# First panel by K halves, activations ahead of weights, and norm 1's squares by token row

### Which function is being tuned?

```python
def rms_norm(x, g):
    xf = x.astype(jnp.float32)
    y = xf * lax.rsqrt(jnp.mean(xf * xf, axis=-1, keepdims=True) + EPS)
    return (y * g.astype(jnp.float32)).astype(x.dtype)

def first_block(x, ...):
    h = rms_norm(x, norm1_g[l])
    proj = h @ w_in[l]            # 1024 x 2048: q, k, v, u
    q, k, v, u = ...
    q = rms_norm(q, q_norm_g[l])
    k = rms_norm(k, k_norm_g[l])
    a = neighbourhood_attention(q, k, v, rpb[l])
    p = multiscale_pool(u, w_pool[l], pool_scale[l])
    x = x + jnp.concatenate([a, p], axis=-1) @ w_out[l]
    h2 = rms_norm(x, norm2_g[l])
    x = x + (jax.nn.silu(h2 @ w_gate[l]) * (h2 @ w_up[l])) @ w_down[l]
    return x

def reference(x, ...):
    x = first_block(x, ...)
    return second_block(x, ...)   # attention, convolution, gates, feed-forward, final norm
```

### Which lines change?

The first panel's two blocks are loaded, rounded and subtracted in halves of the contraction (512 rows each), the first halves ahead of the second half of x. The second half of x is loaded before the second halves of the weights, and TensorE turns it after the first block's first half. ScalarE makes the first panel's high parts in 128x512 pieces between the activations. The low part h_lo of norm 1 is computed from the transposed chunk in PSUM instead of its copy xT, so the bank is released by h_lo. The squares of x are taken from x as loaded, a row per token, with ScalarE's accumulator; VectorE writes each tile's 128 sums on a diagonal, and the matmul with ones sums and spreads them. Before, eight squared chunks of xT were added one by one.

```diff
@@ SyncE
             load_x(0)
-            for n in range(2):
-                load(IN1 + n, n % 2, [cols(w_in[0], n * 256), cols(w_in[0], n * 256 + P)])
+            load_first(0, first_landed)
+            load_x(1)
+            load_first(KC // 2, w_landed[0])
+            load(IN1 + 1, 1, [cols(w_in[0], 256), cols(w_in[0], 256 + P)])
+            def load_first(k0, signals):
+                for m in range(2):
+                    sp.dma_start(
+                        w_stage[:, 0, m * HALF + k0 * P:m * HALF + k0 * P + FIRST].rearrange("p (k c) -> p k c", c=P),
+                        cols(w_in[0][k0 * P:k0 * P + FIRST, :], m * P).rearrange("(k p) c -> p k c", p=P))\
+                      .then_inc(signals[m], 16)
@@ GpSimd
-            for n in range(5):
+            for half, (signal, done) in enumerate(((first_hi, first_lo), (w_hi_ready, w_lo_ready))):
+                for m in range(2):
+                    pool.wait_ge(signal, m + 1)
+                    c = slice(m * HALF + half * FIRST, m * HALF + (half + 1) * FIRST)
+                    pool.tensor_tensor(w_lo[:, 0, c], w_stage[:, 0, c], low_of(w_hi[:, 0, c]),
+                                       ALU.subtract).then_inc(done, 1)
+            for n in range(1, 5):
                 low_part(n, n % 2)
@@ ScalarE
             for m in range(KC):
                 act.wait_ge(x_ready, m + 1)
                 act.activation(chunk(h_hi, m), chunk(xT, m), ACT.Copy, scale=col("norm1", m)).then_inc(x_scaled, 1)
                 if m < 2:
-                    high_part(0, 0, m)
+                    first_high(0, m, first_landed, first_hi)
+                if m in (4, 5):
+                    first_high(1, m - 4, w_landed[0], w_hi_ready)
             high_part(1, 1, 0)
             high_part(1, 1, 1)
-            for m in range(KC):
-                act.activation(chunk(sq_start, m), chunk(xT, m), ACT.Square).then_inc(x_squared, 1)
+            for t in range(NT):
+                for e in range(2):
+                    act.wait_ge(x_landed[e][t], 16)
+                act.activation(sq_start[:, t, :], x_in[:, t, :], ACT.Square,
+                               accum_out=x_sq[:, t:t + 1]).then_inc(x_squared, 1)
@@ VectorE
-            for m in range(KC):
-                dve.wait_ge(x_turned, m + 1)
-                dve.tensor_copy(chunk(xT, m), ps[:, m % 4, :]).then_inc(x_ready, 1)
-                if m:
-                    x_low(0, m - 1, "norm1")
-            x_low(0, KC - 1, "norm1")
-            for m in range(KC):
-                add_squares(0, m, chunk(sq_start, m))
+            def x_low_of_bank(m):
+                dve.wait_ge(x_scaled, m + 1)
+                dve.scalar_tensor_tensor(chunk(h_lo, m), ps[:, m % 4, :], col("norm1", m),
+                                         low_of(chunk(h_hi, m)), ALU.mult, ALU.subtract)\
+                   .then_inc(h_ready, 1)
+            for half in range(2):
+                x_take(4 * half)
+                for m in range(4 * half, 4 * half + 3):
+                    x_take(m + 1)
+                    x_low_of_bank(m)
+                x_low_of_bank(4 * half + 3)
+            for t in range(NT):
+                dve.wait_ge(x_squared, t + 1)
+                dve.tensor_scalar(sq_sum[:, t * P:(t + 1) * P], ident[:, :], x_sq[:, t:t + 1], None,
+                                  ALU.mult).then_inc(sq_added, 1)
@@ TensorE
-            for m in range(KC):
+            def turn_x(m):
                 if m >= 4:
-                    pe.wait_ge(x_ready, m - 3)
+                    pe.wait_ge(h_ready, m - 3)
...
+            for m in range(KC // 2):
+                turn_x(m)
...
             for m in range(2):
-                open_block(0, m)
+                pe.wait_ge(first_lo, m + 1)
                 for k in range(KC // 2):
                     pe.wait_ge(h_ready, k + 1)
                     step(0, (m,), k, H, k == 0, False, banks=-1)
+                if m == 0:
+                    for c in range(KC // 2, KC):
+                        turn_x(c)
+            for m in range(2):
+                open_block(0, m)
             for k in range(KC // 2, KC):
                 pe.wait_ge(h_ready, k + 1)
                 step(0, (0, 1), k, H, False, k == KC - 1, banks=-1)
-            pe.wait_ge(x_ready, KC)
             block(1, 0)
```

More of the change, by code:

```diff
@@ L107, in two_blocks @@
         vec_rows = sb("vec_rows", [P, 3, P])
+        x_sq = sb("x_sq", [P, NT])
         mid = sb("mid", [P, 14400])
@@ L153, in two_blocks @@
         v_t = u_pad
-        sq_start = mid[:, 6144:10240]
+        sq_start = mid[:, 6144:10240].rearrange("p (t d) -> p t d", t=NT)
         BR = 256
@@ L180, in two_blocks @@
         x_landed = [[sem(f"x_landed{t}{e}") for t in range(NT)] for e in range(2)]
+        first_landed = [sem(f"first_landed{m}") for m in range(2)]
+        first_hi = sem("first_hi")
+        first_lo = sem("first_lo")
         norm1_landed = sem("norm1_landed")
@@ L281, in ffn_plan, with squares_before @@
             return plan
+        def squares_before(r):
+            return NT + KC * (r - 1) if r else 0
+        FIRST = HALF // 2
         LAG = 3
@@ L379, in load @@
                 for m, src in enumerate(srcs):
-                    if static(n) and (n, m) == (0, 1):
-                        load_x(1)
                     if not static(n) or n >= 2:
@@ L478, in _ @@
             pool.memset(bias_in_edge[:, :, :], 0.0).then_inc(bias_cleared, 1)
-            for n in range(5):
+            for half, (signal, done) in enumerate(((first_hi, first_lo), (w_hi_ready, w_lo_ready))):
[5 more added lines that the diff above has]
+            for n in range(1, 5):
                 low_part(n, n % 2)
             pool.wait_ge(bias_landed, 16 * 2 * 16)
-            pool.wait_ge(sq_added, KC)
+            pool.wait_ge(sq_added, NT)
             for h in range(HEADS):
@@ L554, in norm_chunk @@
                 if r or m >= 2:
-                    wait_apart(sq_added, KC * r + m - 1)
+                    wait_apart(sq_added, squares_before(r) + m - 1)
                 act.activation(sq[:, par, :], chunk(xT, m), ACT.Square).then_inc(x_squared, 1)
@@ L566, in _, with first_high @@
             act.wait_ge(norm1_ready, 1)
+            def first_high(half, m, signal, done):
+                act.wait_ge(signal[m], 16)
+                c = slice(m * HALF + half * FIRST, m * HALF + (half + 1) * FIRST)
+                act.activation(w_hi[:, 0, c], w_stage[:, 0, c], ACT.Copy).then_inc(done, 1)
             for m in range(KC):
@@ L778, in add_squares @@
             def add_squares(r, m, squares):
-                dve.wait_ge(x_squared, KC * r + m + 1)
+                dve.wait_ge(x_squared, squares_before(r) + m + 1)
                 if not static(m) or m:
-                    dve.wait_ge(sq_added, KC * r + m)
-                dve.wait_ge(sum_cleared, r + 1)
+                    dve.wait_ge(sq_added, squares_before(r) + m)
+                dve.wait_ge(sum_cleared, r)
                 dve.tensor_tensor(sq_sum[:, :], sq_sum[:, :], squares, ALU.add).then_inc(sq_added, 1)
@@ L800, in norm_factor, with x_take @@
                 dve.wait_ge(rs_ready, r + 1)
-            dve.memset(sq_sum[:, :], 0.0).then_inc(sum_cleared, 1)
             dve.wait_ge(norm1_turned, 1)
             dve.tensor_copy(vec[:, 0:KC], ps[:, 5, 0:KC]).then_inc(norm1_ready, 1)
-            for m in range(KC):
+            def x_take(m):
                 dve.wait_ge(x_turned, m + 1)
                 dve.tensor_copy(chunk(xT, m), ps[:, m % 4, :]).then_inc(x_ready, 1)
-                if m:
-                    x_low(0, m - 1, "norm1")
-            x_low(0, KC - 1, "norm1")
-            for m in range(KC):
-                add_squares(0, m, chunk(sq_start, m))
+            def x_low_of_bank(m):
[13 more added lines that the diff above has]
+                                  ALU.mult).then_inc(sq_added, 1)
             dve.wait_ge(vec_turned, 1)
@@ L1180, in norm_sum @@
             def norm_sum(r):
-                pe.wait_ge(sq_added, KC * (r + 1))
+                pe.wait_ge(sq_added, squares_before(r + 1))
                 pe.matmul(ps[:, 4, :], ones[:, :], sq_sum[:, :], start=True, stop=True).then_inc(norm_summed, 1)
@@ L1418, in _ @@
             pe.wait_ge(evacuated, 2 * PANELS)
-            pe.wait_ge(sq_added, 5 * KC)
+            pe.wait_ge(sq_added, squares_before(5))
             for t in range(NT):
```

### What did one profiled run look like?

How to read it: one execution, slowest core, us unless ns; L and a number is a source line. 1 busy time by engine, 2 the same in 40 slices (tenths; PEclk the granted TensorE clock), 3 DMA queues, 4 the chain that set the end, 5 groups by cost and what they waited for, 6 DMA issues and landing times.

```text
span 1273.6 us, 16633 instructions
## 1 busy us (share of the span) xinstructions
PE 1245.7 (98%) x5568; PEld 1005.8 (79%) x5568; DVE 626.7 (49%) x856; ACT 504.1 (40%) x728; POOL 552.7 (43%) x311
## 2 busy tenths in 40 slices
PE   7899999999999999999999999999999999999997
PEld 5677778888888888888777777788888888888876
DVE  6598655432133313375475522256577336632654
ACT  5244534543123222254454444444455224422444
POOL 5283123444444344455322355555345534444441
PEclk9999999999999999999999999999999999999999
DMA  6742113332333233234211223343233333333211
GB/s 187 96 130 90 34 34 100 99 98 79 105 98 99 83 116 95 67 103 116 83 34 42 59 68 88 91 132 116 83 99 99 100 99 99 99 99 96 78 57 67
DMA packets 219505, 115.14 MB, mean 90 GB/s; under 512 B 4195, under 2 KB 217921, under 8 KB 219457
## 3 DMA queue, kind: packets, MB, share of 16 engines
q1 hardware_dynamic: 219441, 114.50, 31.6%
q10 hardware_dynamic: 16, 0.00, 0.0%
HBM read 112.39 MB, written 2.10 MB: 90 GB/s over the span
## 4 chain that ended last, share of the span: by engine, by line
issue 42%; PE 32%; POOL 19%; DMA 2%; SPq 2%; DVE 1%; ACT 1%; POOLq 1%; DVEq 0%; ACTq 0%
PE ps L1153 32%; POOL w_lo L463 19%; DMA w_stage<-in_w_in 2%; SPq L429 1%; POOL mid L456 0%; DVE h_lo L788 0%; SPq L375 0%; POOLq L519 0%; ACT w_hi L543 0%; POOLq L461 0%; DVE xT L807 0%; DVE mid L1140 0%; ACT h_hi L569 0%; DVE mid L1009 0%; PE ps L1421 0%
## 5 line engine op out<-in xcount | busy, mean ns | idle before, releaser
L463 POOL TENSOR_TENSOR w_lo<-w_stage,w_hi 128x1024 fp32r<-128x1024 f32 x218 | 534.5, 2462 | 694.6 <-ACT w_hi L543 694.5
L1153 PE MATMUL ps<-h_hi,w_hi 128*128 128x512 f32 x1104 | 437.9, 397 | 3.2 <-DVE h_lo L788 1.9
L1153 PE MATMUL ps<-h_hi,w_lo 128*128 128x512 f32 x1104 | 430.2, 390 | 0.0
L1153 PE MATMUL ps<-h_lo,w_hi 128*128 128x512 f32 x1104 | 430.1, 390 | 0.0
L543 ACT ACTIVATE w_hi<-w_stage 128x1024 fp32r<-128x1024 f32 x218 | 227.0, 1056 | 365.6 <-PE ps L1153 356.6
L1153 PEld LDWEIGHTS ps<-h_hi,w_hi 128*128 128x128 f32 x1104 | 207.5, 188 | 57.4 <-issue 12.4
L1153 PEld LDWEIGHTS ps<-h_lo,w_hi 128*128 128x128 f32 x1104 | 207.6, 188 | 43.9 <-issue 2.2
L1153 PEld LDWEIGHTS ps<-h_hi,w_lo 128*128 128x128 f32 x1104 | 207.4, 188 | 43.4
L1153 PE MATMUL ps<-g_hi,w_hi 128*128 128x512 f32 x544 | 212.1, 390 | 4.8 <-DVE g_lo L1074 2.9
L1153 PE MATMUL ps<-g_lo,w_hi 128*128 128x512 f32 x544 | 211.7, 389 | 0.0
L1153 PE MATMUL ps<-g_hi,w_lo 128*128 128x512 f32 x544 | 211.7, 389 | 0.0
(11 more groups left out here) (141 smaller groups left out, 751.8 us busy)
## 6 DMA issues: line engine op xcount, KB each, us to landing
w_stage<-in_w_up SPq DMA_DIRECT2D x66, 512.0 KB, 3.8
w_stage<-in_w_in SPq DMA_DIRECT2D x50, 512.0 KB, 3.9
w_stage<-in_w_down SPq DMA_DIRECT2D x32, 512.0 KB, 3.6
w_stage<-in_w_gate SPq DMA_DIRECT2D x22, 512.0 KB, 3.8
w_stage<-in_w_out SPq DMA_DIRECT2D x16, 512.0 KB, 3.5
w_stage<-in_w_down SPq DMA_DIRECT2D x16, 384.0 KB, 3.0
mid<-in_x SPq DMA_DIRECT2D x8, 256.0 KB, 6.2
w_stage<-in_w_attn_branch SPq DMA_DIRECT2D x8, 256.0 KB, 2.7
```

The costliest lines, as they stand in the source:

```text
L463: pool.tensor_tensor(w_lo[:, s, c], w_stage[:, s, c], low_of(w_hi[:, s, c]), ALU.subtract).then_inc(w_lo_ready, 1)
L1153: ins = pe.matmul(bank(par if banks is None else banks, m), a, b, start=first and i == 0, stop=last and i == 2)
```

### What were the times without the change?

| | us |
|---|---|
| median of 3 runs | 1278.41 |
| lowest and highest run | 1275.68, 1279.85 |
| span of the profiled execution | 1273.6 |
| TensorE matmul busy | 1245.7 (98%) |
| VectorE busy | 626.7 (49%) |
| ScalarE busy | 504.1 (40%) |
| GpSimd busy | 552.7 (43%) |

### What was expected?

TensorE bounds the opening; its 10 us lead is then limited by the weights behind SyncE's bias loads. Queue shift 3.9 plus slack 1.5 leaves 5.4 us: 1278.4 - 5.4 = 1273.0 us, range 1268.0 to 1277.0.

### Faster or slower?

The edit hardly moved the run time (-0.36%).

| | before | changed |
|---|---|---|
| median, us | 1278.24 (8 runs) | 1273.72 (8 runs) |
| lowest and highest, us | 1275.68, 1280.09 | 1266.80, 1279.24 |
| ratio, 95% interval | | 0.9964, 0.9947 to 0.9981 |
| span of the profiled execution, us | 1273.6 | 1270.8 (its own time 1272.55) |
| TensorE, VectorE, ScalarE, GpSimd busy, us | 1245.7, 626.7, 504.1, 552.7 | 1244.5, 614.0, 503.6, 551.2 |

The kernel is 4.5 us faster (1278.24 - 1273.72), a little under the forecast 5.4. The interval allows 2.4 to 6.8 us, and the runs of the changed kernel spread wider than those of the kernel before: three of the eight (1276.88, 1277.32 and 1279.24 us) took as long as it does. Busy time hardly tells where the gain is: VectorE lost 12.7 us of work, of which 4.45 us had held TensorE. The opening does.

A forecast was written before the change was run, and what follows sets the result against it.

The forecast's parts named there:

- the forecast 5.4: Whole kernel: 5.4 us faster, as 3.9 us from the earlier SyncE queue plus 1.5 us of slack at the sixth panel.
- The first panel's earlier start, 3.5 us: Opening: first panel starts with half its weights down, near 11.5 us, and TensorE turns x's second half inside it; 3.5 us.
- The wait for the squares, 4.5 us: Sum of norm 1: with squares from ScalarE and four 128x128 products, the sum should no longer wait; 4.5 us.
- The clock, 2.5 us: Around the sum of norm 1: low clock no longer costs some 1.5 us after the idle stretch and about 1 us in the sum.
- The queue moves by 3.9 us: SyncE's queue behind the second panel's low parts, bias loads then fifth panel: released at about 26.1 instead of 29.96, 3.9 us sooner.
- New waits at the fifth or sixth panel, and 5.4 us left: Fifth or sixth panel: TensorE, 10 us early, meets new waits for weights there and keeps 5.4 us.
- Behind that I expect nothing to give it back.: After the fifth and sixth panels: no further loss of the 5.4 us, as attention starts from the same panels.
- The way to a slower kernel: Third to fifth panels: earlier bias loads collide with weights, fifth lands no sooner, TensorE waits seven microseconds, restarts at half clock; 1281 us.

### Why was the prediction right, and where it was not?

The prediction was that TensorE, some 10 us early after the sum of norm 1, would be stopped by weights that come behind the bias loads, and keep 5.4 us: 1273.0 us. The changed kernel took 1273.72 us, 4.5 us under the kernel before (0.9964, 0.9947 to 0.9981).

**Main cause.** Two things that the change does give TensorE a head start. Its first panel begins sooner, so that it reaches the sum of the squares 3.7 us sooner; and the sum no longer waits 4.45 us for VectorE's additions, behind which the clock stood at the lower level at a price of 1.7 us. At 52 us the head start is 9.2 us. But the weights come through another queue: SyncE issues 32 small loads of the attention bias and then the fifth panel, and that queue moved by only some 4 us, so that TensorE now waits 2.3 us for the fifth panel and 0.9 us for the sixth. About 4.5 us are left.

The runs bear this out. The new squares put alone into the kernel before gained nothing (1.0012, 1.0000 to 1.0024); with 30 of the 32 bias loads left out they gained 7.5 us (0.9941, 0.9924 to 0.9958), while the kernel before did not move without those loads (1.0008, 0.9996 to 1.0020). The rest of the change, with the squares left as they were, was not clear of nothing (0.9993, 0.9979 to 1.0007). Both together ran at 0.9964, so beside the new squares the rest is worth 6.1 us (1.0012 to 0.9964). Without the bias loads it is worth nothing beside them (0.9941 and 0.9943). So the new squares supply the time on TensorE, and the rest of the change supplies the earlier queue that lets about 4.5 us of it through. What the loads still hide of the whole change is by the medians 2.7 us, from 0.9964 to 0.9943, which is not clear of the noise; the trace shows it as the waits of 2.3 and 0.9 us.

**The first panel's earlier start, 3.5 us.** Right: TensorE reached the sum at 31.08 us, where it had stood idle from 34.79. Some of it may be the execution: the first products of the profiled one ran at full rate, while without the bias loads the same kernel's first nine ran at half rate, which cost 1.7 us.

**The wait for the squares, 4.5 us.** Right: it is gone; VectorE's 13.05 us of additions became 2.9 us that end at 26.17. The trace of the kernel before also shows why the additions took so long:

```profile
30.78 5.51 POOL L463 TENSOR_TENSOR w_lo<-w_stage,w_hi 128x1024 fp32r<-128x1024 f32 x2 [0.83 <-ACT w_hi L543]
...
31.37 2.71 DVE L783 TENSOR_TENSOR sq_sum<-sq_sum,mid 128x512 f32<-128x512 f32 x1
...
36.94 0.69 DVE L783 TENSOR_TENSOR sq_sum<-sq_sum,mid 128x512 f32<-128x512 f32 x1
```

Four of the eight additions took 0.69 us each. The four others ran into GpSimd's subtractions for the weights and took 1.53, 2.73, 2.71 and 2.67 us, 6.9 us more than four at 0.69. That is more than the wait of 4.45 us, so by this estimate the same eight additions away from GpSimd's work would have been done at about 32.3 us, before TensorE came at 34.79. No kernel tried that alone.

**The clock, 2.5 us.** Too large. It was made of 1.5 us from the windows and 1 us from the sum's own 2.08 us, but both are the same low stretch. It cost 1.7 us in the profiled execution, and 2.8 to 3.0 us in the three other traces in which the sum still waits. The head start at 52 us was 9.2 us, not 10.

**The queue moves by 3.9 us.** Right for the fifth panel, which landed 3.96 us sooner (66.28 to 62.32). The sixth panel's low parts came 4.5 us sooner.

**New waits at the fifth or sixth panel, and 5.4 us left.** The waits are there, 2.3 and 0.9 us. At the sixth panel TensorE was about 5.5 us ahead (its first product of that panel from about 87.0 to 81.43). That the forecast 5.4 fits so well is in part luck: the queue gave 4.5 us there and not 3.9, and the slack before was about 1.1 us (TensorE came at about 87.0, the first low part was ready at 85.9) and not 1.5.

**"Behind that I expect nothing to give it back."** This step failed, by about one microsecond. At 81.25 us one VectorE instruction of the norm of k took 3.02 us; the same one took 1.52 before, at 87.27, where it met only the end of GpSimd's subtraction. It reads two operands from SBUF and now falls against that subtraction for the sixth panel, from 79.03 to 83.73 us. VectorE was 6.0 us ahead just before it and 4.5 us just behind it (reciprocals from 83.89 to 77.86 and from 88.71 to 84.20), and the scores come 4.7 us sooner. The Trainium skill, page "SBUF — State Buffer", section "SBUF: two separate sides", says that a VectorE operation with two inputs from SBUF and a GpSimd operation reading SBUF hold a shared pair of ports one at a time, and that the later one blocks. The traces agree: the low part of norm 1 took 2.33 us beside GpSimd when it read xT, and 0.74 us when it read PSUM. It also fits the slow additions above.

**Clock later on.** In the profiled execution of the changed kernel five microseconds from 720 us had a granted clock of 0.66, 1.7 us lost, behind a wait of 2.9 us that the kernel before passed at full clock in its own. That is how a head start of 4.5 us at that wait (723.66 to 719.15) became 2.8 in the two spans (1273.6 and 1270.8). Such falls come or stay out from one execution to the next: the changed kernel without 30 bias loads had none there, and the kernel before with the new squares alone lost 3.0 us.

**The way to a slower kernel**, the earlier bias loads keeping the fifth panel from landing sooner, did not show.

What stays open: with the new squares alone and all loads in place the median gains nothing, but the one trace of it is that of a quick execution, 5.2 us ahead at the first read of scores and without a wait at the fifth panel. So that TensorE waits there in the other executions, and that a new fall of the clock follows, is argued from the two ratios, 1.0012 and 0.9941, and not seen. Which of the halves, the order and the read from PSUM moves the queue was not tried apart. Nor is it explained why, without the bias loads, the whole change gained no more than its squares alone (0.9943 and 0.9941, on two chips, each within 0.0018). In the two traces it is 1.4 us ahead of them at the first read of scores (98.45 and 99.81), in spite of its half-rate opening. The wide spread of the changed kernel's eight runs, 1266.80 to 1279.24 us, is not explained either.

### What carries over to other kernels?

Before removing a wait, look for the next thing on another queue that has little slack against the same engine; here about 1 us of slack at the sixth panel, and the 4.5 us by which its queue moved, decided what 9 us were worth. Two changes that each measure as nothing can be worth something together when each uncovers the other's limit, so test them in a table of four, and take the suspected limit away as well. Leaving out the suspected loads in both the old and the new kernel told in one step whether they cost time by themselves or only hid a gain. When a wait is for an engine's work, look first at the time of each of its instructions: here four of eight equal additions took two to four times as long as the others, 6.9 us in all, and the wait was 4.45 us.

### What was not expected of the hardware?

- TensorE's opening rate differs between executions of nearly the same code: products of 128x512 started 0.43 us apart until 15.7 us in one and 0.23 us apart from 11.20 us on in another. The profile's granted clock says 1.00 for both. The Trainium skill, page "TensorE: Matmul & The Clock Gate", section "What's actually happening", says that the number of slow matmuls at a kernel's start differs from run to run; these two traces agree, with nine slow products in one and none in the other.
- A wait of 2.9 us near 720 us, the same in all, was followed by no loss in one execution, 1.7 us in another and 3.0 us in a third. The idle wait of 4.2 to 4.5 us at the sum cost 1.7 us of clock in one trace and 2.8 to 3.0 us in the three others that have it.
- Equal VectorE additions of two operands in SBUF, 128x512, took 0.69 us alone and up to 2.73 us beside a GpSimd subtraction.
- The 32 bias loads took 18.69, 18.87, 19.64 and 16.18 us to issue in four executions, and a panel behind them took 13 to 16 us to land, where the median panel lands in 3.9 us.
